# A transformer block pair on one core: order of the half-swap transfer, its splits and the next FFN's input in the key/value stage

### What does this kernel compute?

```python
def build_shared_kv(x, c, kv_norm_g, kv_ada_w, kv_ada_b, kv_w, cmp_pos, cmp_w1, cmp_w2):
    shift, scale = jnp.split(jax.nn.silu(c) @ kv_ada_w + kv_ada_b, 2, axis=-1)
    h = modulate_pre(x, kv_norm_g, shift, scale)
    kv = (h @ kv_w).reshape(B, S, N_BRANCH, 2, G, dh)      # 3 branches, keys and values, 4 groups of 64
    kv = jnp.transpose(kv, (2, 3, 0, 4, 1, 5))
    tok = jnp.arange(n_cmp)[:, None] * 16 + jnp.arange(32)[None, :]       # n_cmp = 15
    blocks = kv[0][:, :, :, tok] + cmp_pos[:, None, None, None]
    blocks = blocks.reshape(2, B, G, n_cmp, 32 * dh)
    hid = jax.nn.gelu(jnp.einsum('kbgnf,kfh->kbgnh', blocks, cmp_w1))
    kv_cmp = jnp.einsum('kbgnh,khd->kbgnd', hid, cmp_w2)
    ...
# next: h = modulate_pre(x, ...); y = swiglu_ffn(h, w_in, w_out)
```

### Which lines change?

SyncE issues the two swap transfers ahead of the first compression chunk. ScalarE and VectorE split the swapped half before they turn to group kv1, and split the next FFN's input (`high10`, `low10`) behind kv1. ScalarE and VectorE prepare chunk c+6 (`prep_to(c + 7)`) between the swapped half and kv1's copy on ScalarE, and behind kv1's evacuation on VectorE. Chunk c+7 is prepared between the two halves of the FFN input's split, and VectorE no longer makes the low part of chunk c+8 ahead of kv2's evacuation but behind it.

```diff
             for g in range(3):
                 for h in range(2):
                     chunk(CH["kv"] + 2 * g + h, src_in512(I["kv_w"], 512 * g, h))
+            need(sp, "S", "kv0")
+            for u in range(2):
+                sp.dma_start(kvs[64 * u:64 * u + 64], kvc[64 - 64 * u:128 - 64 * u]).then_inc(kv_swapped, 16)
             for kv in range(2):
                 for h in range(2):
                     chunk(CH["cmp"] + 2 * kv + h, src_in256(I["cmp_w1"][kv], 0, 8 * h))
-                    if kv == h == 0:
-                        need(sp, "S", "kv0")
-                        for u in range(2):
-                            sp.dma_start(kvs[64 * u:64 * u + 64], kvc[64 - 64 * u:128 - 64 * u]).then_inc(kv_swapped, 16)
...
@@ ScalarE
             for hf in range(2):
                 split_high(kvc, hf, hf)
             prep_to(c + 6)
-            for k in range(4):
-                high10(k)
-            zcopy("kv1", [kslc[:, 0, :], kslc[:, 1, :], vtmp["slc"][:, 0, :], vtmp["slc"][:, 1, :]])
-            prep_to(c + 7)
             act.wait_ge(cmp_in, 64)
             S(AC(eh[:, :, 512:528], pos2, ACT.Copy), "epos")
             act.wait_ge(kv_swapped, 32)
             for hf in range(2):
                 split_high(kvs, hf, 1 - hf)
+            prep_to(c + 7)
+            zcopy("kv1", [kslc[:, 0, :], kslc[:, 1, :], vtmp["slc"][:, 0, :], vtmp["slc"][:, 1, :]])
+            for k in range(4):
+                high10(k)
+            prep_to(c + 8)
             for k in range(4, KT):
                 high10(k)
             prep_to(c + 9)
...
@@ VectorE
             for hf in range(2):
                 split_low(kvc, hf, hf)
             prep_to(c + 6)
-            for k in range(4):
-                low10(k)
-            need(dve, "S", "kv0")
-            dve.wait_ge(multiplied, c + 4)
-            zevac("kv1", "Y")
-            prep_to(c + 7)
             need(dve, "S", "epos")
             S(TT(el[:, :, 512:528], pos2, eh[:, :, 512:528].bitcast(F32), ALU.subtract))
             dve.wait_ge(kv_swapped, 32)
             for hf in range(2):
                 split_low(kvs, hf, 1 - hf)
+            need(dve, "S", "kv0")
+            dve.wait_ge(multiplied, c + 4)
+            zevac("kv1", "Y")
+            prep_to(c + 7)
+            for k in range(4):
+                low10(k)
+            prep_to(c + 8)
             for k in range(4, KT):
                 low10(k)
-            prep_to(c + 9)
             need(dve, "S", "kv1")
             dve.wait_ge(multiplied, c + 6)
             zevac("kv2", "AB")
```

### What does the profiler show before the change?

How to read it: one execution, slowest core, us unless ns; L and a number is a source line. 1 busy time by engine, 2 the same in 40 slices (tenths; PEclk the granted TensorE clock), 3 DMA queues, 4 the chain that set the end, 5 groups by cost and what they waited for, 6 DMA issues and landing times.

```text
span 2103.4 us, 39168 instructions
## 1 busy us (share of the span) xinstructions
PE 2059.9 (98%) x16828; PEld 2015.1 (96%) x16828; DVE 1542.7 (73%) x1932; ACT 1042.9 (50%) x1212; POOL 219.6 (10%) x352
## 2 busy tenths in 40 slices
PE   9999999999899999999999999999999999999998
PEld 8999999999899997999998999999999999999998
DVE  7788879888668888688876366677898455757554
ACT  6544646345643467553455453365446454346543
POOL 1111101111311110111110000011211000001000
PEclk9999999999999999999999999999999999999999
DMA  9898656995699941389946555458996455545663
GB/s 347 303 353 303 222 201 224 367 351 195 198 329 369 373 154 41 102 311 323 328 162 197 184 183 177 162 177 308 363 350 204 161 191 187 174 161 171 213 221 118
DMA packets 265550, 497.39 MB, mean 236 GB/s; under 512 B 17185, under 2 KB 146593, under 8 KB 265122
## 3 DMA queue, kind: packets, MB, share of 16 engines
q1 hardware_dynamic: 230354, 366.42, 51.4%
q0 software_dynamic: 35024, 128.47, 16.2%
HBM read 491.16 MB, written 1.05 MB: 234 GB/s over the span
## 4 chain that ended last, share of the span: by engine, by line
PE 83%; DVE 9%; ACT 3%; DMA 2%; issue 1%; POOL 1%; SPq 0%; DVEq 0%; ACTq 0%
PE PY L581 8%; PE PA L581 8%; PE PY L583 8%; PE PA L583 8%; PE PA L582 8%; PE PY L582 8%; PE PB L581 8%; PE PB L583 7%; PE PB L582 7%; DVE wlo L1690 2%; ACT whi L1202 1%; DMA raw<-w_ff 1%; PE PA L666 1%; PE PA L621 1%; PE PB L621 1%
## 5 line engine op out<-in xcount | busy, mean ns | idle before, releaser
L1690 DVE TENSOR_TENSOR wlo<-raw,whi 128x2048 fp32r<-128x2048 f32 x327 | 749.4, 2301 | 325.9 <-ACT whi L1202 324.9
L1202 ACT ACTIVATE whi<-raw 128x2048 fp32r<-128x2048 f32 x321 | 612.1, 1912 | 488.1 <-DMA raw<-ffn_w_in 206.6
L581 PE MATMUL PY<-opB_hi,whi 128*128 128x256 f32 x1344 | 378.5, 282 | 6.5 <-DVE wlo L1690 6.5
L583 PE MATMUL PY<-opB_hi,wlo 128*128 128x256 f32 x1344 | 375.7, 280 | 0.0
L582 PE MATMUL PY<-opB_lo,whi 128*128 128x256 f32 x1344 | 375.6, 279 | 0.0
L581 PE MATMUL PA<-opA_hi,whi 128*128 128x256 f32 x1120 | 316.8, 283 | 4.3 <-DVE wlo L1690 4.3
L583 PE MATMUL PA<-opA_hi,wlo 128*128 128x256 f32 x1120 | 315.7, 282 | 0.0
L582 PE MATMUL PA<-opA_lo,whi 128*128 128x256 f32 x1120 | 314.8, 281 | 0.0
L581 PE MATMUL PB<-opA_hi,whi 128*128 128x256 f32 x1024 | 289.0, 282 | 1.5 <-DVE wlo L1690 1.5
L583 PE MATMUL PB<-opA_hi,wlo 128*128 128x256 f32 x1024 | 288.1, 281 | 0.0
L582 PE MATMUL PB<-opA_lo,whi 128*128 128x256 f32 x1024 | 287.2, 280 | 0.0
(11 more groups left out here) (387 smaller groups left out, 3950.2 us busy)
## 6 DMA issues: line engine op xcount, KB each, us to landing
raw<-ffn_w_in SPq DMA_DIRECT2D x176, 512.0 KB, 6.3
scr<-adat POOLq DMA_DIRECT2D x160, 512.0 KB, 6.4
raw<-w_in SPq DMA_DIRECT2D x144, 512.0 KB, 4.4
raw<-w_ff SPq DMA_DIRECT2D x128, 512.0 KB, 4.7
raw<-ffn_w_out SPq DMA_DIRECT2D x88, 512.0 KB, 5.7
adaw<-adat POOLq DMA_DIRECT2D x80, 512.0 KB, 6.8
raw<-w_branch SPq DMA_DIRECT2D x48, 512.0 KB, 4.5
raw<-a_w_in SPq DMA_DIRECT2D x24, 512.0 KB, 4.6
```

What stands on the lines that cost most here:

```text
L581: nc.tensor.matmul(o_, w1, rhs(xh), start=start, stop=False, skip_group_check=True)
L583: return nc.tensor.matmul(o_, w2_, rhs(xh), start=False, stop=stop, skip_group_check=True)
L1202: AC(whi[slot][:, 0:w], raw[slot][:, 0:w], ACT.Copy).then_inc(hi_ready, 1)
L1690: TT(wlo[slot][:, 0:w], raw[slot][:, 0:w], whi[slot][:, 0:w].bitcast(F32), ALU.subtract).then_inc(lo_ready, 1)
```

### What were the times without the change?

| quantity | value |
|---|---|
| median of 3 runs | 2102.34 us |
| profiled execution, own time | 2105.1 us |
| span of its trace | 2103.4 us |
| TensorE matmul busy | 2059.9 us (98%) |
| VectorE busy | 1542.7 us (73%) |
| ScalarE busy | 1042.9 us (50%) |
| GpSimd busy | 219.6 us (10%) |
| mean of one high copy of a chunk, ScalarE line 1202 | 1912 ns |
| mean of one low part of a chunk, VectorE line 1690 | 2301 ns |
| median from issue to landing of a 512 KB half of `cmp_w1`, 520 to 590 us | 4.4 us |
| GpSimd, x times rstd into `t10` (line 2458), from 528.54 us | 10.61 us |
| GpSimd, scale and shift of `t10` (line 2461), from 539.13 us | 5.06 us |
| last matmul of kv2 starts | 547.3 us |

### What did the forecast say?

TensorE was taken to bound the stage except in two waits. Recovering 5.4 + 2.0 = 7.4 us from 2102.3 gave 2094.9 us, range 2092.8 to 2098.8.

### Faster or slower?

The kernel needs nearly the same time, 0.47% less.

The changed kernel took 2091.99 us (median of 6 runs, 2089.18 to 2095.12), the kernel before 2101.81 us beside it (6 runs, 2098.89 to 2105.51). The ratio is 0.9953 (95% interval 0.9943 to 0.9963), so about 9.9 us less (7.8 to 12.0). Timed a second time, the same kernel took 2095.01 us against 2101.48 us: ratio 0.9974 (0.9959 to 0.9989), 5.5 us less by the ratio (2.3 to 8.6), 6.5 us by the medians.

The account below looks back on a forecast made before the run.

Parts of the forecast that it names:

- The first wait: TensorE's 3.72 us standstill before the first compression matmul, awaiting the swapped half's low split; goes with its slow clock, 5.4 us.
- The second wait: TensorE's 2.29 us standstill before the last compression chunk; 0.5 to 1.5 us left, 1.3 to 4 us recovered.
- the ring: Chunk c+9 can be issued only when kv2 ends, at 547.5; ready at 557.0, while TensorE wants it at 556.5.
- The slow clock: Lower granted clock for some 3.4 us after each of the two waits, a loss of about 1.65 and 1.7 us.
- The sum forecast for the stage: From kv2's end through compression: 5.4 us from the first wait plus 2.0 from the second, 7.4 us.
- the scatter of the rest of the kernel: Behind compression: the FFN keeps TensorE at 98%, its chunks released earlier too, so the gain stays; no spread stated.
- The rival: Swap lands late; kv1's evacuation and all chunks behind slip, new wait before each compression chunk, 2105 us; slower given 0.03.

### Why the mechanism was right and the time fell outside the range

**The main cause.** The kernel is faster because ScalarE and VectorE no longer do work that isn't yet needed ahead of work that TensorE waits for. From the last product of kv2, the last group of `kv_w`, to the first of the next FFN (called the stage) the trace before shows 22.3 us, that of the changed kernel 14.7, and a second trace of the changed kernel 14.7 again: 7.7 us. With the new order of the splits alone, the swap's transfers where they were, the stage took 14.9 us and the kernel 2094.19 against 2102.01 us; with the transfers moved alone, the stage took 21.0 us and the kernel 2102.58. Of the order, two parts were put back singly (below); the place of kv1's copy was not.

**The first wait (said: 3.72 us and its slow clock go, 5.4 us).** It was gone. The swapped half of the compression's operand was split by 539.6 us, and chunk c+6, the first of the four compression chunks c+6 to c+9, had its low part at 543.2, where 540 and 544 were forecast. That the FFN's input stood in the way is shown: with half of it put back ahead of the swapped half, ScalarE again waited 4.72 us for GpSimd, and the stage grew by 2.5 us. The kernel took 2097.89 against 2095.01 us, a difference no larger than that between two series of the changed kernel.

**The second wait (said: bound by the ring, whose slot for chunk c+9 comes free only when kv2 ends, 0.5 to 1.5 us left, 1.3 to 4 us recovered).** 1.1 us were left, as two waits of 0.7 and 0.4 us. The first of them wasn't forecast: chunk c+8's low part now comes behind kv2's evacuation and ended at 553.2 us. That this exchange of places pays is shown: with VectorE's low part of chunk c+8 put back ahead of kv2's evacuation, one wait of 3.57 us came back, the stage grew by 4.2 us and the kernel took 2099.80 us. It is the larger of the two parts of the order that were put back singly, and the forecast spoke of it in half a sentence only. That sentence had kv2's copy done by 551 us, and the ring as what binds chunk c+9. In the changed kernel this copy ran from 551.03 to 552.7 us; the chunk's second transfer, issued at 546.9, landed 5.2 us later, at 552.1, and ScalarE turned to the chunk at 552.64, straight from the copy. By these times the copy still stood in front, by about half a microsecond, which is about as much as the last wait (0.4 us); no run took the copy away. The 4 us at the upper end of the forecast don't fit its own terms either: with at least 0.5 us of waiting left, 2.3 - 0.5 + 1.7 = 3.5 us were the most. 2.6 us came back, 1.2 of waiting and 1.4 of clock.

**The slow clock (said: 1.65 and 1.7 us for two stretches).** This term was mis-sized. The granted clock falls to half (from 2.4 to 1.2 GHz) for 3.4 us, but the compression's products then start every 0.21 us instead of every 0.126, 1.7 times as far apart and not twice. By that, 3.4 x (1 - 0.126/0.21) is 1.4 us. With the transfers alone moved, a trace with the same two waits had one stretch fewer, and its stage was 22.3 - 21.0 = 1.4 us shorter. The sum forecast for the stage, 7.4 us, still met 7.7, since the forecast had counted only a part of the second wait's clock as won: waits 6.0 - 1.1 = 4.9, clock 2 x 1.4 = 2.8.

**The step that failed: the scatter of the rest of the kernel, put at nothing (said: the gain stays, 2094.9 us, 2092.8 to 2098.8).** The measured 2091.99 us is 0.8 below the low end. The forecast took 7.4 us off the median of three runs, 2102.34 us, where six gave 2101.81, and its low end is that median less the whole 9.4 us of waits and slow clock in the stage. It gave the rest of the kernel no spread of its own. In eight traces the program behind the stage, the same in all, took 1529.1 to 1533.9 us (span less the start of the first FFN product: 2103.4 - 569.6 before, 2091.1 - 560.9 changed). Much of that goes with the lower clock, which falls elsewhere in each trace: with three such stretches behind the stage it took 1529.1 to 1531.6 us (four traces), with four 1531.7, with five 1532.9 to 1533.9 (three traces). The trace before has it in these stretches outside the stage, among others (length, busy time of TensorE, its weight loads, VectorE, ScalarE and GpSimd, granted clock, DMA, GB/s; 0.66 is the mean of both levels):

```profile
759.00:764.00 5.00, 5.00 (x31) 5.00 (x32) 1.61 (x5) 1.32 (x4) 0.00 (x0) 0.66 0.60 207
...
875.00:880.00 5.00, 5.00 (x31) 5.00 (x32) 1.25 (x4) 1.04 (x3) 0.00 (x0) 0.66 0.64 210
```

and the changed kernel's second trace in these:

```profile
1063.00:1068.00 5.00, 5.00 (x32) 5.00 (x31) 3.59 (x10) 3.28 (x9) 0.44 (x1) 0.66 0.36 134
1421.00:1426.00 5.00, 5.00 (x32) 5.00 (x31) 3.30 (x3) 4.64 (x4) 0.00 (x0) 0.66 0.85 322
```

TensorE had stood still for 2.40 us just ahead of the last of these. The changed kernel's first trace has the same wait at the same place in the program, and the full clock behind it (the two waits, the second trace's first, then the stretch):

```profile
1420.44 0.36 PE L580 MATMUL PY<-opB_hi,whi 128*128 128x256 f32 x1 [2.40 <-DVE wlo L1690]
```
```profile
1417.98 0.36 PE L580 MATMUL PY<-opB_hi,whi 128*128 128x256 f32 x1 [2.40 <-DVE wlo L1690]
```
```profile
1418.00:1423.00 5.00, 5.00 (x42) 5.00 (x43) 3.19 (x3) 4.53 (x4) 0.00 (x0) 1.00 0.97 358
```

Without the few microseconds at the end of the kernel, before has eight such stretches (two in the stage, six outside) and the changed kernel four and six in its two traces, none in the stage. Behind the stage they are five before and three and five after. The Trainium skill, page "TensorE: Matmul & The Clock Gate", Part 1, calls the slow products at a kernel's start run-variable; the traces here show the like in the middle of one, four stretches in one trace of the changed kernel and six in the other.

The same kernel gained 9.9 us in one series of six and 5.5 in another, with the 7.7 us of the stage between them. The twelve executions together have a median of 2093.5 us, inside the range, so that luck had a part in the first series' 2091.99. So the surplus over the forecast in the first series needs no second mechanism, though one of some tenths of a microsecond isn't excluded. Whether the change brings the lower clock less often behind the stage as well stays open: the mean granted clock over the changed kernel's runs was 0.995 in the first series and 0.994 in the second, 0.993 before.

**The rival (said: the early wait for the swap makes all behind it late, 2105 us).** ScalarE did wait, 1.2 us for the swap and 2.0 for chunk c+6, but had that time: even with the landing 2 us later, and ScalarE waiting 3.63 us for it, TensorE lost 0.2 us.

### What carries over to other kernels?

Where two helping engines run in program order ahead of a bound engine, list for each piece of their work when the bound engine wants it and when its input is there, and order by the first; an input that is itself late, from a slower engine, belongs behind everything that is wanted sooner. A refill of a ring that turns around just in time is spoiled by a 3 us block in front of it (kv2's evacuation and copy, from 556.98 to 560.1 us in the trace before), and letting a block of 1.4 us, that evacuation, go ahead of one low part was worth 4.2 us here. For a gain below half a per cent, read the stage in the trace (14.7 us twice) as well as the clock on the wall (9.9 and 5.5 us gained), and give the range of a forecast the spread of the rest of the kernel.

### What did the hardware show that was not expected?

- The same wait brings the lower clock in one execution and not in the next. In both traces of the changed kernel TensorE stood still for 2.40 us, until 1417.98 us in one and 1420.44 in the other; the granted clock behind it was 1.00 over 5 us in the first and 0.66 in the second. Before the last compression chunk it was the same: behind a wait of 2.29 us the clock fell in the trace before, and behind one of 2.34 us, with the transfers alone moved, it didn't. A fall can follow a much shorter wait: in the changed kernel's second trace the stretch from 1063 us on comes behind one of only 0.55 us, until 1060.83. Ahead of every fall in the eight traces, those at the end of the kernel left out, TensorE had stood still shortly before, for 0.55 us at the least.
- The swap's two transfers of 256 KB landed in 3.7 us when issued ahead of a chunk of 1 MB (in the changed kernel and with the transfers alone moved), and in 6.0 us right behind it (before, and with the order alone changed).
- GpSimd's eight scale-and-shift instructions took 5.06 us before, 8.13 us in the changed kernel and 5.98 us with the FFN's input first, with the same data. With the swap's transfers alone moved they took 5.08 us, with the order alone changed 8.14, so what VectorE and ScalarE do beside them makes the difference. The row of the changed kernel:

```profile
538.04 8.13 POOL L2461 TENSOR_SCALAR scr<-scr,scl,mod 128x256 f32<-128x256 f32 x8
```

  The Trainium skill, page "SBUF — State Buffer", section "SBUF: two separate sides", has VectorE and GpSimd share a pair of ports as an exclusive lock, which a VectorE operation with two inputs in SBUF takes against a GpSimd operation that reads SBUF. The direction agrees (5.06 against 8.13 us); no run here isolates it. It cost TensorE nothing, as the input was wanted only at 560.88 us.
